# A row gate moved from the last combine into the expert stage, and the last combine's weighted sum moved to diagonal products on TensorE

## The chip, the cores and the metric

The kernel runs on one NeuronCore of a Trainium2 chip. Its engines are TensorE (PE in the profile; PEld is its weight load), VectorE (DVE), ScalarE (ACT), GpSimd (POOL) and SyncE (SP), with 16 DMA engines that their queues share: q1 is SP's queue, q10 ACT's, q0 GpSimd's. The time is that of one execution on the device in microseconds, and comparisons take the median of several runs. The kernel before took 2774.67, 2778.38 and 2775.13 us: a median of 2775.13.

## The reference

Two transformer blocks follow each other, over 512 tokens of width D = 1024, in float32. The change touches only the end of the second: its experts and its last norm. For every token the router has chosen K2 = 2 experts with two shares; an expert is a gated layer (silu(x·w_gate) · (x·w_up), then ·w_down). With g the block's gate row (1024 numbers, the same for all tokens), what is computed is

```
total = share0 * y[expert 0] + share1 * y[expert 1]
x     = ALPHA2 * x + g * total
out   = (x - mean(x)) / sqrt(var(x) + 1e-5) * gain + bias
```

## The kernel before

The program is a chain of stages; each engine has its own instruction stream, and semaphores join the streams. Two stages at the end matter.

**The second experts** (`second_expert_blocks`). Rows are sorted by expert into blocks of 32 rows; 40 blocks make 10 tiles of four (Q = 4), and an overflow loop takes at least one more. The weights of a turn (3 MB) go through six slots, and SP issues their loads as slots come free. A block goes through three products on TensorE, in an order written out: `first(at+2)`, `join(at+1)`, `second(at)`. DVE copies the first product's sums out of PSUM (`keep_sums`), ACT makes the silu, DVE multiplies (`activate`) and transposes (`turn_act`), and ACT copies the second product into the buffer `y` (`keep_y`, L2463). `y` holds two tiles. After a tile's fourth block ACT issues four DMAs that store the tile to `slot_rows` in DRAM (L2467, 128 KB each); the copy of the first block two tiles later waits until they have landed. At the same tile boundary TensorE transposes the rows of the tile after next (`turn_tile`, L2340), and ACT scales them into `turned` with eight activations (`keep_rows`, L2445), behind its four DMA issues. The next silu stands behind all that in ACT's stream.

**The last combine** (`combine_last`). GpSimd issues eight gathers of 128 rows x 4 KB (four pairs, one for each tile t of 128 tokens). Per tile ACT scales the first row of the pair (`halve`, L2686), DVE adds the second (L2720), multiplies by the gate row (L2728), adds the residual and takes the sum (L2729), and makes the mean (L2731). ACT squares and sums (L2694) and takes the root (L2697); DVE makes the reciprocal (L2712) and a shift (L2724); ACT normalizes (L2703), DVE multiplies by `gain` (L2716), GpSimd adds `bias` (L2680), and SP stores the tile (L2660). DVE begins the next tile before it finishes one. The last tile is finished by DVE alone, in two halves (L2738, L2744), and stored in halves (L2663). SP loads the gate row at the start, `gain` and `bias` when the first pair has landed. TensorE has nothing to do in this stage.

Of the kernel before, what the change touches and what calls it, by code (L numbers as in the profile page):

```python
# [2238 lines left out]
def second_expert_blocks(core, k, r, rows, y_rows, args, by_rank, ranks, tiles):  # L2239
# [23 lines left out]
    with buffers(core, gu=[P, HELD, 2, DC * FF2], down=[P, HELD, fk * D], rows=[P, 2, D], turned=[P, 2, DC, P],  # L2263
                 mods=[P, 2, DC], scale=[P, DC], sums=[P, 2, 2 * FF2], sil=[P, 2, FW], act=[P, FW], act_turned=[P, 2, fk, RB], y=[P, 2, Q, YW],
                 slot_ids=[P, 1, I32]) as b, \
# [172 lines left out]
        def _(act):  # L2438
# [18 lines left out]
            def keep_y(at):  # L2457
                t, q = at // Q, at % Q
                act.wait_ge(s.used, done["second", at])
                if q == 0 and t >= 2:  # L2460

                    act.wait_ge(y_stored[t % 2], 16 * Q * (t // 2))
                act.copy(b.y[:, t % 2, q], psum[:, 2 + at % 2, 0:YW]).then_inc(s.y_kept, 1)  # L2463
                if q == Q - 1:
                    act.wait_ge(s.y_kept, at + 1)
                    for g in range(Q):
                        act.dma_start(y_rows[t * P:(t + 1) * P, g * YW:(g + 1) * YW].rearrange("(q r) n -> r q n", r=RB),  # L2467
                                      b.y[g * RB:(g + 1) * RB, t % 2]).then_inc(y_stored[t % 2], 16)

            act.dma_start(b.mods[:], k.rows2[0:1, 3 * D:5 * D].rearrange("o (a p k) -> (o p) a k", a=2, k=DC))\  # L2470
                .then_inc(s.mods_loaded, 16)
            act.wait_ge(s.scaled, 1)
# [3 lines left out]
            for at in range(n):  # L2476
                if at + 1 < n:
                    silu(at + 1)
                keep_y(at)
                if at % Q == Q - 1 and at // Q + 2 < tiles:  # L2480
                    keep_rows(at // Q + 2)
            more = over_count(act)
            with act.Fori(0, more) as i:
# [14 lines left out]
                act.wait_ge(s.slots_free, i * 2 + 4)  # L2498

                act.wait_ge(s.y0_stored, i * (16 * Q) + 16 * Q * (tiles // 2))  # L2500
                act.sem_inc(s.taken, 1)
                act.copy(b.y[:, 0, 0], psum[:, 2, 0:YW]).then_inc(s.y_kept, 1)
# [10 lines left out]
        def _(dve):  # L2513
# [13 lines left out]
            dve.wait_ge(s.mods_loaded, 16)  # L2527
# [3 lines left out]
            for at in range(n):  # L2531
# [13 lines left out]
                turn_act(at % 2)  # L2545

            more = over_count(dve)
            with dve.Fori(0, more) as i:

                dve.wait_ge(s.act_ready, i + n)  # L2550
                dve.wait_ge(s.slots_free, i * 2 + 3)
                dve.sem_inc(s.taken, 1)
                keep_sums(0)
                activate(i + n, 0)

                dve.wait_ge(s.y_kept, i + n)
                dve.sem_inc(s.taken, 1)
                turn_act(0)

# [79 lines left out]
def combine_last(core, k, r, y_rows, gain, bias, out):  # L2639
# [3 lines left out]
    with buffers(core, got=[P, TX, K2, D], total=[P, TX, D], junk=[P, D], gate=[P, D], gain=[P, D], bias=[P, D],  # L2643
                 sums=[P, TX], means=[P, TX], squares=[P, TX], roots=[P, TX], rates=[P, TX], shifts=[P, TX],
                 eps=[P, 1], warm=[P, 1]) as b, \
            stage(core, "last", "gate_loaded", "gain_loaded", "bias_loaded", "eps_set", "warmed", "halved", "summed",
                  "squared", "rooted", "rated", "scaled", "gained", "tile_done", "half_done", "vector_step", "stored",
                  pool_dma=("pair0", "pair1", "pair2", "pair3")) as (block, s):
# [4 lines left out]
        def _(sync):  # L2653
            sync.dma_start(b.gate[:], on_all(k.rows2[0:1, 5 * D:6 * D])).then_inc(s.gate_loaded, 16)
            sync.wait_ge(pair[0], 16 * K2)
            sync.dma_start(b.gain[:], on_all(gain)).then_inc(s.gain_loaded, 16)
            sync.dma_start(b.bias[:], on_all(bias)).then_inc(s.bias_loaded, 16)
            for t in range(last):
                sync.wait_ge(s.tile_done, t + 1)
                sync.dma_start(out_rows[t], k.x[:, t]).then_inc(s.stored, 16)  # L2660
            for h in range(2):
                sync.wait_ge(s.half_done, h + 1)
# [5 lines left out]
        def _(pool):  # L2668
# [8 lines left out]
            pool.wait_ge(s.bias_loaded, 16)  # L2677
            for t in range(last):
                pool.wait_ge(s.gained, t + 1)
                pool.tensor_tensor(k.x[:, t], b.total[:, t], b.bias[:], ALU.add).then_inc(s.tile_done, 1)  # L2680

        @block.scalar
        def _(act):
            def halve(t):
                act.wait_ge(pair[t], 16 * K2)
                act.activation(b.got[:, t, 0], b.got[:, t, 0], ACT.Copy, scale=r.gates[:, t, 0:1]).then_inc(s.halved, 1)  # L2686
# [3 lines left out]
            halve(0)  # L2690
            halve(1)
            for t in range(TX):
                act.wait_ge(s.summed, t + 1)
# [5 lines left out]
                if t + 2 < TX:  # L2699
                    halve(t + 2)  # L2700
                if t < last:
                    act.wait_ge(s.rated, t + 1)
                    act.activation(b.total[:, t], k.x[:, t], ACT.Identity, scale=b.rates[:, t:t + 1],  # L2703
                                   bias=b.shifts[:, t:t + 1]).then_inc(s.scaled, 1)

        @block.vector
        def _(dve):
            step = Steps(dve, s.vector_step)

            def rate(t):  # L2710
# [3 lines left out]
            def times_gain(t):  # L2714
                dve.wait_ge(s.scaled, t + 1)
                dve.tensor_tensor(b.total[:, t], b.total[:, t], b.gain[:], ALU.mult).then_inc(s.gained, 1)  # L2716

            for t in range(TX):
                dve.wait_ge(s.halved, t + 1)
                step(dve.scalar_tensor_tensor(out=b.total[:, t], in0=b.got[:, t, 1], scalar=r.gates[:, t, 1:2],  # L2720
                                              in1=b.got[:, t, 0], op0=ALU.mult, op1=ALU.add))
# [668 lines left out]
```

## Time and profile before

| what | us |
|---|---|
| three runs | 2774.67, 2778.38, 2775.13 (median 2775.13) |
| the profiled execution's own time | 2774.38 |
| its span on the core | 2772.2 |
| second experts, 40 blocks and the overflow block | 2564 to 2731 |
| last combine | 2731 to 2772.2 |

The page's first part gives busy time by engine: PE 2178.7 us (79% of the span), DVE 1039.0, ACT 717.4, POOL 269.8. These are averages over many stages with different limits, so both stages are read from their own stretches. In a timeline a row is start, duration, engine, line, operation, output<-inputs and shapes; brackets give the idle time of the engine ahead of it and what ended it. A name with q (ACTq, SPq) is the engine's sequencer issuing DMAs. PEclk is the clock granted to TensorE: 1.00 is its higher level of 2.4 GHz, 0.50 its lower of 1.2 GHz.

### The profile page before, as it was taken

Reading aid. Unit: us, or ns where it says so; the run is one execution under the profiler, and the core shown is the slowest. Engines: PE = TensorE matmul, PEld = TensorE weight load, DVE = VectorE, ACT = ScalarE, POOL = GpSimd, SP = SyncE. Lnnn points to the kernel's source line nnn. Section 1 sums busy time; section 2 is a strip of 40 time slices with the busy share of each in tenths; the row PEclk is TensorE's granted clock in tenths of the full one; section 3 lists DMA queues with packets and bytes.
Section 4 is the critical chain, followed back from the end, with each engine's and each line's share of the span. In section 5 each row is a group of like instructions: output and inputs, shape, how many; then the busy total and the mean of one; then the engine's idle time right before and its main releaser. Section 6 shows DMA issues by size and latency. Waiting matters only on the chain. (4 is left out here: it accounts for less than half of the span.)

```text
span 2772.2 us, 44293 instructions
## 1 busy us (share of the span) xinstructions
PE 2178.7 (79%) x18412; PEld 1264.9 (46%) x18412; DVE 1039.0 (37%) x1853; ACT 717.4 (26%) x1765; POOL 269.8 (10%) x226
## 2 busy tenths in 40 slices
PE   4979789749889989889888845999299668393792
PEld 2955256533333433333333313889166448382340
DVE  2225465433222322222222206222666564535234
ACT  3223445211111111011110102212566513412332
POOL 0000000000000000000000002000298112000002
PEclk8989789869999999999999976999699888695896
DMA  5346610248999999999999955220000000201994
GB/s 211 107 186 223 273 51 11 97 181 340 422 421 420 420 422 421 421 422 420 422 421 421 419 233 183 93 77 16 6 1 1 1 0 1 107 30 47 405 419 181
DMA packets 145517, 620.52 MB, mean 224 GB/s; under 512 B 33253, under 2 KB 63973, under 8 KB 92073
## 3 DMA queue, kind: packets, MB, share of 16 engines
q1 hardware_dynamic: 117240, 572.35, 50.9%
q0 software_dynamic: 8064, 29.36, 2.8%
q10 hardware_dynamic: 20016, 16.02, 1.8%
q8 instruction: 145, 2.38, 0.4%
q14 instruction: 52, 0.42, 0.0%
HBM read 584.37 MB, written 33.32 MB: 223 GB/s over the span
## 5 line engine op out<-in xcount | busy, mean ns | idle before, releaser
L2043 PE MATMUL psum<-w,x 128*32 128x512 f32 x5184 | 617.7, 624 | 130.3 <-DMA w<-in_w_mlp 105.5
L2043 PEld LDWEIGHTS psum<-w,x 128*32 128x32 f32 x5184 | 164.8, 113 | 527.1 <-issue 354.4
L731 PE MATMUL psum<-high 128*128 128x512 f32 (+3 forms) x832 | 292.7, 352 | 36.6 <-DVE low L753 36.6
L2199 DVE TENSOR_TENSOR u<-psum,x 128x512 f32<-128x512 f32 x81 | 56.0, 692 | 702.8 <-PE psum L2043 702.8
L2052 PE MATMUL psum<-w,act_turned 128*32 128x256 f32 x5184 | 297.0, 381 | 3.8 <-DVE act_turned L2208 3.5
L731 PE MATMUL psum<-high,low 128*128 128x512 f32 (+3 forms) x832 | 291.9, 351 | 0.0
L731 PE MATMUL psum<-low,high 128*128 128x512 f32 (+3 forms) x832 | 291.8, 351 | 0.0
L2052 PEld LDWEIGHTS psum<-w,act_turned 128*32 128x32 f32 x5184 | 169.3, 111 | 157.1 <-issue 60.1
L753 DVE TENSOR_TENSOR low<-weight_slots,high 128x1024 fp32r<-128x1024 f32 (+3 forms) x84 | 89.3, 1067 | 291.9 <-ACT high L747 291.5
L731 PEld LDWEIGHTS psum<-high 128*128 128x128 f32 x832 | 160.3, 193 | 57.7 <-ACT high L747 37.4
L731 PEld LDWEIGHTS psum<-high,low 128*128 128x128 f32 x832 | 160.0, 192 | 20.2
L731 PEld LDWEIGHTS psum<-low,high 128*128 128x128 f32 x832 | 159.9, 192 | 20.1
L2140 ACT ACTIVATE sig<-glu 128x256 f32<-128x256 f32 x81 | 34.5, 426 | 499.7 <-DVE glu L2200 499.6
L747 ACT CAST high<-weight_slots 128x1024 fp32r<-128x1024 f32 (+3 forms) x84 | 77.0, 921 | 316.8 <-PE psum L731 309.0
L2131 ACT ACTIVATE x<-psum,cols,scale1f 128x128 f32<-128x128 f32 x160 | 58.1, 470 | 207.6 <-PE psum L2043 172.5
L2014 POOL DMA_INDIRECT x<-token_rows,slot_token x20 | 19.0, 949 | 899.8 <-PE psum L2034 876.0
L344 PE MATMUL psum<-weight_slots,mix 128*32 128x512 f32 x384 | 61.6, 784 | 55.1 <-DMA weight_slots<-in_w_ada 32.0
L1125 ACT ACTIVATE weight_slots<-psum,shifts 128x768 f32<-128x768 f32 x96 | 86.7, 903 | 66.3 <-DVE shifts L1177 66.3
L1176 DVE TENSOR_REDUCE peaks<-psum 128x1 f32<-128x768 f32 x96 | 91.6, 954 | 26.3 <-PE psum L1045 25.9
L2148 ACT COPY x<-psum 128x256 f32<-128x256 f32 x80 | 29.8, 373 | 240.7 <-DMA slot_rows<-x 155.3
L2354 PE MATMUL psum<-gu,turned 128*32 128x512 f32 x656 | 81.7, 616 | 10.0 <-ACT turned L2490 6.2
L1056 PE MATMUL psum<-ident,weight_slots 128*128 128x128 f32 x576 | 85.2, 278 | 4.1 <-ACT weight_slots L1125 3.6
(484 smaller groups left out, 2874.3 us busy)
## 6 DMA issues: line engine op xcount, KB each, us to landing
w<-in_w_mlp SPq DMA_DIRECT2D x192, 2048.0 KB, 28.9
weight_slots<-in_w_ada SPq DMA_DIRECT2D x12, 2048.0 KB, 10.9
weight_slots<-in_w_mod SPq DMA_DIRECT2D x12, 2048.0 KB, 11.1
weight_slots<-in_w_in SPq DMA_DIRECT2D x9, 2048.0 KB, 8.3
gu<-in_w_gate SPq DMA_DIRECT2D x16, 1024.0 KB, 27.3
gu<-in_w_up SPq DMA_DIRECT2D x16, 1024.0 KB, 29.3
down<-in_w_down SPq DMA_DIRECT2D x16, 1024.0 KB, 29.4
weight_slots<-in_w_out SPq DMA_DIRECT2D x6, 2048.0 KB, 11.1
```

Of the source, the lines that this page charges most:

```text
L344: mm = pe.matmul(out[c * 32:(c + 1) * 32], self.c[:, which, kp * self.KP + i, :], rows[:, i, c * BANK:(c + 1) * BANK], start=kp == 0 and i ...
L731: mm = pe.matmul(psum[:, p.group % 8, 0:p.width], *p.operands(x, weights[:, n % 2], u * QK_ + kc, kc), start=p.first and u == 0 and kc == ...
L747: act.copy(w.high[:, n % 2, :, 0:chunks[j].source.shape[2]], piece(j, u)).then_inc(s.high_made, 1)
L753: dve.tensor_tensor(w.low[at], piece(j, u), w.high[at].bitcast(F32), ALU.subtract).then_inc(s.low_made, 1)
L1056: mm = pe.transpose(turned_ps[j % 2][:, t * P:(t + 1) * P], probs[head % 2][:, t, j * P:(j + 1) * P], k.ident[:])
L1125: act.activation(probs[c][:, t], rows_ps[t % 2], ACT.Exp, scale=scale, bias=b.shifts[:, c, t:t + 1], accum_out=b.sums[:, c, t:t + 1]).then ...
L1176: step(dve.tensor_reduce(b.peaks[:, c, t:t + 1], rows_ps[t % 2], AX, ALU.max))
L2043: mm = pe.matmul(psum[g * RB:(g + 1) * RB, bank, :], b.turned[:, kc, q * RB:(q + 1) * RB], w[:, i, g * BANK:(g + 1) * BANK], start=kc == 0 ...
L2052: mm = pe.matmul(psum[g * RB:(g + 1) * RB, 2 + parity, 0:YW], b.act_turned[:, parity, kc, :], w[:, i, g * YW:(g + 1) * YW], start=kc == 0, ...
L2131: ins = act.activation(b.turned[:, m, :], psum[:, 4 + m // 4, (m % 4) * P:(m % 4 + 1) * P], ACT.Identity, scale=k.scale1f[:, m:m + 1], bia ...
L2199: step.reach(dve.tensor_tensor(b.u[:], psum[:, bank, :], b.bias[:], ALU.add), s.biased, at + 1)
L2354: mm = pe.matmul(psum[g * RB:(g + 1) * RB, bank, :].rearrange("p (a n) -> p a n", a=2), b.turned[:, half, kc, q * RB:(q + 1) * RB], b.gu[: ...
```

## The change

In the expert stage the gate row is loaded into a new buffer `gate` by four more DMAs on ACT's queue. DVE instead of ACT moves the second product out of PSUM, and multiplies it by the gate there; the wait for the stored tile goes with it from ACT to DVE. The four store issues of a tile come behind `keep_rows` and no longer ahead of it. The same two edits are made in the overflow loop.

In the last combine ACT makes eight diagonal 128x128 matrices from the identity and the shares. TensorE multiplies the gathered rows by them and sums both in PSUM: 16 products of 128x128 by 128x512. DVE adds the residual straight from PSUM, and does `gain` and `bias` with two three-operand instructions. `halve`, the gate's multiplication, the shift, ACT's normalizing and GpSimd's addition are gone. `gain` and `bias` are loaded at the start of the stage, and the gate row isn't.

```diff
@@ second_expert_blocks, ACT
-            def keep_y(at):
...
-                act.copy(b.y[:, t % 2, q], psum[:, 2 + at % 2, 0:YW]).then_inc(s.y_kept, 1)
-                if q == Q - 1:
-                    act.wait_ge(s.y_kept, at + 1)
...
+            def store_y(t):
+                act.wait_ge(s.y_kept, (t + 1) * Q)
...
+            for g in range(Q):
+                act.dma_start(b.gate[g * RB:(g + 1) * RB],
+                              on_all(k.rows2[0:1, 5 * D + g * YW:5 * D + (g + 1) * YW], RB)).then_inc(s.mods_loaded, 16)
...
-                keep_y(at)
-                if at % Q == Q - 1 and at // Q + 2 < tiles:
-                    keep_rows(at // Q + 2)
+                if at % Q == Q - 1:
+                    if at // Q + 2 < tiles:
+                        keep_rows(at // Q + 2)
+                    store_y(at // Q)
@@ second_expert_blocks, DVE
+            def keep_y(at):
+                t, q = at // Q, at % Q
+                dve.wait_ge(s.used, done["second", at])
+                if q == 0 and t >= 2:
+                    dve.wait_ge(y_stored[t % 2], 16 * Q * (t // 2))
+                dve.tensor_tensor(b.y[:, t % 2, q], psum[:, 2 + at % 2, 0:YW], b.gate[:], ALU.mult).then_inc(s.y_kept, 1)
...
                 turn_act(at % 2)
+                if at:
+                    keep_y(at - 1)
@@ combine_last
-            sync.dma_start(b.gate[:], on_all(k.rows2[0:1, 5 * D:6 * D])).then_inc(s.gate_loaded, 16)
-            sync.wait_ge(pair[0], 16 * K2)
...
-                pool.tensor_tensor(k.x[:, t], b.total[:, t], b.bias[:], ALU.add).then_inc(s.tile_done, 1)
+        @block.tensor
+        def _(pe):
+            for t in range(TX):
+                pe.wait_ge(s.spread_out, t + 1)
+                pe.wait_ge(pair[t], 16 * K2)
+                for j in range(K2):
+                    for c in range(D // BANK):
+                        mm = pe.matmul(psum[:, 2 * t + c, :], b.shares[:, t, j], b.got[:, t, j, c * BANK:(c + 1) * BANK],
+                                       start=j == 0, stop=j == K2 - 1)
+                mm.then_inc(s.shared, 1)
...
+                    ins = act.activation(b.shares[:, t, j], k.ident[:], ACT.Copy, scale=r.gates[:, t, j:j + 1])
...
+                step(dve.scalar_tensor_tensor(out=k.x[:, t], in0=k.x[:, t], scalar=ALPHA2, in1=sums_ps[:, t],
+                                              op0=ALU.mult, op1=ALU.add, accum_out=b.sums[:, t:t + 1]))
```

ACT's stream at a tile boundary of the expert stage, before: the fourth silu of a tile, the copy, the stores, the eight scalings, the next silu.

```order
L2455 ACTIVATE sil<-psum 128x64
L2463 COPY y<-psum 128x256
L2467 DMA slot_rows<-y 32x4x256 x4
L2445 ACTIVATE turned<-psum,mods,scale 128x128 x8
L2455 ACTIVATE sil<-psum 128x64
L2463 COPY y<-psum 128x256
```

ACT's stream after, from the start of the stage through the first boundary.

```order
L2463 DMA mods<-rows 128x2x8
L2466 DMA gate<-rows 32x256 x4
L2445 ACTIVATE turned<-psum,mods,scale 128x128 x8
L2455 ACT_TABLE_LOAD
L2455 ACTIVATE sil<-psum 128x64
L2445 ACTIVATE turned<-psum,mods,scale 128x128 x8
L2455 ACTIVATE sil<-psum 128x64 x4
L2445 ACTIVATE turned<-psum,mods,scale 128x128 x8
L2460 DMA slot_rows<-y 32x4x256 x4
L2455 ACTIVATE sil<-psum 128x64 x4
```

The copies have left ACT, and the four stores (now L2460) stand between the eight scalings and the next silu.

DVE's stream in the expert stage, one block, before:

```order
L2515 COPY sums<-psum 128x512
L2519 TENSOR_TENSOR act<-sil,psum 128x64
L2524 STREAM_TRANSPOSE act_turned<-act 128x64
L2515 COPY sums<-psum 128x512
```

and after, where the product with the gate stands behind the transposition and ahead of the next block's copy of sums:

```order
L2507 COPY sums<-psum 128x512
L2511 TENSOR_TENSOR act<-sil,psum 128x64
L2516 STREAM_TRANSPOSE act_turned<-act 128x64
L2525 TENSOR_TENSOR y<-psum,gate 128x256
L2507 COPY sums<-psum 128x512
```

DVE's stream in the last combine, one inner tile, before:

```order
L2720 SCALAR_TENSOR_TENSOR total<-got,gates 128x1024
L2712 RECIPROCAL rates<-roots 128x1
L2724 TENSOR_TENSOR shifts<-means,rates 128x1
L2728 TENSOR_TENSOR total<-total,gate 128x1024
L2729 SCALAR_TENSOR_TENSOR x,sums<-x,total 128x1024
L2731 TENSOR_SCALAR means<-sums 128x1
L2716 TENSOR_TENSOR total<-total,gain 128x1024
```

and after:

```order
L2724 SCALAR_TENSOR_TENSOR x,sums<-x,psum 128x1024
L2726 TENSOR_SCALAR means<-sums 128x1
L2717 RECIPROCAL rates<-roots 128x1
L2719 SCALAR_TENSOR_TENSOR x<-scaled,rates,bias 128x1024
L2732 SCALAR_TENSOR_TENSOR scaled<-x,means,gain 128x1024
```

Four instructions of 1024 columns have become three, and the reciprocal and the L2719 behind it belong to the tile before.

## Rows read from the trace of the kernel before

**Rows 1.** Two stretches: start:end, length, busy us by engine, PEclk, DMA share, GB/s.

```profile
2600.00:2650.00 50.00, 48.76 (x660) 22.46 (x653) 16.95 (x48) 20.19 (x64) 2.95 (x4) 1.00 1.02 419
2740.00:2772.00 32.00, 0.00 (x0) 0.00 (x0) 27.62 (x33) 13.22 (x19) 11.93 (x5) 0.50 0.44 174
```

**Rows 2.** The chain of waits in the last combine: start, us, piece.

```profile
2733.24 5.82 DMA got<-slot_rows,dest
2751.50 1.99 DVE shifts L2724
```

**Rows 3.** Timeline of the last combine: the last tile on DVE.

```profile
2761.78 1.23 DVE L2729 SCALAR_TENSOR_TENSOR x<-x,total 128x1024 f32<-128x1024 f32 x1
2763.05 0.15 DVE L2731 TENSOR_SCALAR means<-sums 128x1 f32<-128x1 f32 x1
2764.26 1.28 DVE L2738 SCALAR_TENSOR_TENSOR total<-x,means,gain 128x1024 f32<-128x1024 f32 x1
2765.57 0.17 DVE L2712 RECIPROCAL rates<-roots 128x1 f32<-128x1 f32 x1
2765.77 3.18 DVE L2744 SCALAR_TENSOR_TENSOR x<-total,rates,bias 128x512 f32<-128x512 f32 x2
```

**Rows 4.** GpSimd's additions there: count, ns min/median/max, first and last start.

```profile
L2680 POOL TENSOR_TENSOR x<-total,bias x3: 3236/3315/3315, 2750.2 to 2764.4; 128x1024 f32<-128x1024 f32 x3
```

**Rows 5.** The output's five stores, L2660 and L2663.

```profile
DMA to landing us min/median/max: 2.6/2.6/2.8
```

**Rows 6.** The first layer's combine: additions without (L2628) and with a PSUM operand (L2623).

```profile
L2628 DVE SCALAR_TENSOR_TENSOR total<-got,gates,total x12: 1283/1285/1285, 1669.1 to 1696.6; 128x1024 f32<-128x1024 f32 x12
L2623 DVE SCALAR_TENSOR_TENSOR total<-got,gates,psum x4: 1280/1281/1281, 1667.8 to 1691.9; 128x1024 f32<-128x1024 f32 x4
```

**Rows 7.** Timeline: f32 products of 512 columns that begin after idle time.

```profile
1663.86 13.99 PE L2605 MATMUL psum<-bias,spread_turned 32*128 32x512 f32 x16 [10.97 <-DMA bias<-in_b_mlp]
2205.21 5.43 PE L3031 MATMUL psum<-weighted,b_rows 128*128 128x512 f32 x8 [5.70 <-POOL weighted L3008]
...
2207.93 0.33 PEld L3031 LDWEIGHTS psum<-weighted,b_rows 128*128 128x128 f32 x1 [0.52 <-issue]
2208.76 0.19 PEld L3031 LDWEIGHTS psum<-weighted,b_rows 128*128 128x128 f32 x1 [0.50 <-issue]
```

**Rows 8.** A stretch after L495's 32 transpositions began at 2521.28; columns as in rows 1.

```profile
2526.00:2528.00 2.00, 1.34 (x11) 1.10 (x10) 1.43 (x2) 1.37 (x2) 0.00 (x0) 0.96 1.05 311
```

**Rows 9.** TensorE's waits, 2576 to 2712: us in total, times, longest.

```profile
PE psum L2370 <- DVE act_turned L2524: 2.7, 5, 1.0
```

**Rows 10.** The weight load's waits, 2596 to 2712.

```profile
PEld psum L2370 <- DVE act_turned L2524: 5.6, 10, 1.3
```

**Rows 11.** Timeline: a tile boundary of the expert stage, and the stage's end.

```profile
2609.49 1.05 PE L2370 MATMUL psum<-down,act_turned 128*32 128x256 f32 x16
2610.47 1.15 PE L2340 MATMUL psum<-ident,rows 128*128 128x128 f32 x8
2611.01 2.02 ACTq L2467 DMA_DIRECT2D slot_rows<-y  x4
2613.13 2.90 ACT L2445 ACTIVATE turned<-psum,mods,scale 128x128 f32<-128x128 f32 x8 [2.15 <-issue]
2616.42 0.37 ACT L2463 COPY y<-psum 128x256 f32<-128x256 f32 x1 [0.27 <-DMA slot_rows<-y]
2703.19 1.88 PE L2354 MATMUL psum<-gu,turned 128*32 128x512 f32 x13 [0.46 <-DMA gu<-in_w_up]
```

**Rows 12.** ACT's sequencer at a silu's wait, and the activations ahead of it.

```profile
L2454 ACTq EVENT_SEMAPHORE  x1: 17/17/17, 2600.4 to 2600.4; - x1
L2445 ACT ACTIVATE turned<-psum,mods,scale x8: 450/468/490, 2600.2 to 2602.6; 128x128 f32<-128x128 f32 x8
```

**Rows 13.** DVE products of 128x256 out of PSUM, by line.

```profile
L1194 DVE TENSOR_TENSOR q<-psum,shares 128x256 f32<-128x256 f32 x16 | 6.8, 425 | 8.8 <-PE psum L1074 8.8
```

**Rows 14.** ACT's DMA queue, 2615 to 2675: packets, MB, share of 16 engines.

```profile
q10 hardware_dynamic: 2653, 2.42, 11.7%
```

More of the change, by code:

```diff
@@ L2558, in _ @@
                 turn_act(0)
+                dve.wait_ge(s.slots_free, i * 2 + 4)
+                dve.wait_ge(s.y0_stored, i * (16 * Q) + 16 * Q * (tiles // 2))
+                dve.sem_inc(s.taken, 1)
+                dve.tensor_tensor(b.y[:, 0, 0], psum[:, 2, 0:YW], b.gate[:], ALU.mult).then_inc(s.y_kept, 1)
 def combine(core, k, name, r, y_rows, rows, top, alpha, bias=None, x_rows=None):
@@ L2642, in combine_last @@
     half = D // 2
[L2643 to L2648, printed above, removed]
+    psum = core.psum
+    sums_ps = psum[:, :, :].rearrange("p (t c) n -> p t (c n)", t=TX)
+    with buffers(core, got=[P, TX, K2, D], shares=[P, TX, K2, P], scaled=[P, 2, D], junk=[P, D], gain=[P, D], bias=[P, D],
+                 sums=[P, TX], means=[P, TX], squares=[P, TX], roots=[P, TX], rates=[P, TX], eps=[P, 1], warm=[P, 1]) as b, \
+            stage(core, "last", "rows_loaded", "eps_set", "warmed", "spread_out", "shared", "averaged", "squared",
+                  "rooted", "finished", "vector_step", "stored", pool_dma=("pair0", "pair1", "pair2", "pair3")) as (block, s):
         pair = [s.pair0, s.pair1, s.pair2, s.pair3]
@@ L2698, in _ @@
                                bias=b.eps[:, 0:1]).then_inc(s.rooted, 1)
[L2699 to L2704, printed above, removed]
         @block.vector
@@ L2708, in _, with finish @@
             step = Steps(dve, s.vector_step)
-            def rate(t):
+            def finish(t):
                 dve.wait_ge(s.rooted, t + 1)
                 step(dve.reciprocal(b.rates[:, t:t + 1], b.roots[:, t:t + 1]))
-            def times_gain(t):
-                dve.wait_ge(s.scaled, t + 1)
-                dve.tensor_tensor(b.total[:, t], b.total[:, t], b.gain[:], ALU.mult).then_inc(s.gained, 1)
+                for at in (slice(0, half), slice(half, D)) if t == last else (slice(0, D),):
+                    dve.scalar_tensor_tensor(out=k.x[:, t, at], in0=b.scaled[:, t % 2, at], scalar=b.rates[:, t:t + 1],
+                                             in1=b.bias[:, at], op0=ALU.mult, op1=ALU.add).then_inc(s.finished, 1)
@@ L2735, in _ @@
-                if t:
-                    times_gain(t - 1)
-            dve.wait_ge(s.summed, TX)
-            step(dve.scalar_tensor_tensor(out=b.total[:, last], in0=k.x[:, last], scalar=b.means[:, last:TX],
-                                          in1=b.gain[:], op0=ALU.add, op1=ALU.mult))
-            rate(last)
-            dve.wait_ge(s.bias_loaded, 16)
-            for h in range(2):
-                at = slice(h * half, (h + 1) * half)
-                dve.scalar_tensor_tensor(out=k.x[:, last, at], in0=b.total[:, last, at], scalar=b.rates[:, last:TX],
-                                         in1=b.bias[:, at], op0=ALU.mult, op1=ALU.add).then_inc(s.half_done, 1)
+                dve.wait_ge(s.shared, t + 1)
@@ L2748, in expert_layer @@
+                step(dve.scalar_tensor_tensor(out=b.scaled[:, t % 2], in0=k.x[:, t], scalar=b.means[:, t:t + 1],
+                                              in1=b.gain[:], op0=ALU.add, op1=ALU.mult))
+            finish(last)
 def expert_layer(core, k, args, which):
```

60 lines of the change are left out of this document (19 added, 41 removed).

## The prediction, made before the changed kernel ran

> **What bounds the kernel now.** I read the stretches of both stages first, because busy shares of the whole span mix stages with other limits. Through the expert stage TensorE is busy 48.8 of 50 us while the DMA engines stand at 1.02 of full and move 419 GB/s [rows 1]: two engines lie close together, and which one decides is seen at the end of the stage. There the last tile's first product waits 0.46 us for a weight load [rows 11]. So TensorE is ahead of the weights by then, and DMA bytes set the end. The last combine is another matter: TensorE does nothing, and DVE is busy 27.6 of 32 us [rows 1]. The chain of waits there is the first gathered pair, which lands 5.82 us after its second issue, at 2739.06, and then DVE almost without a gap [rows 2].
>
> Part of that DVE time is no work. The shift of 128x1 lasts 1.99 us [rows 2]; most of that is waiting. It ends at 2753.49, and GpSimd's addition, begun at 2750.2 and 3.24 long [rows 4], ends at 2753.4. The first half of the last tile's finish is hit as well: both halves together take 3.18 us [rows 3] where 1024 columns take 1.28. GpSimd's three additions begin at 2750.2 to 2764.4 [rows 4], two periods of 7.1 us: that is DVE's period for a tile.
>
> **The last combine, step by step.** Removed for each tile are one DVE instruction of 1024 columns, the shift with its stall of 1.8, ACT's halving and normalizing, and GpSimd's addition; added are four products of TensorE and a PSUM operand.
>
> *When the first pair lands.* Gain and bias (1 MB) are now requested ahead of it where 0.5 MB of gate row was. At the 419 GB/s of rows 1 another 0.5 MB is 1.25 us if it all stands in front; nothing if the gathers are held by their own latency. I take 0.5, so 2739.55; bounds 0 and 1.5.
>
> *TensorE, tile 0.* The trace has no such products in this stage, so I bound them. An f32 product leaves two records: L2605's loop issues 8 and the trace has 16 [rows 7]. At the lower clock a record of 512 columns comes every 0.85 us (2207.93 to 2208.76 is 0.83, 13.99 / 16 is 0.87), at the higher one every 0.427, half of it. TensorE will have idled 12 us and starts at the lower clock. When does it rise? In L3031, which has the same shape, the weight load shrinks from 0.33 to 0.19 at 2208.76, 3.5 us after the start [rows 7]. L495's transpositions began at 2521.28, and the clock stands at 0.96 from 2526 on [rows 8], so it rose 4.7 after the start at the latest. But L2605, with 32 rows instead of 128, ran 14 us at the lower pitch throughout [rows 7]. I take 4.2, nearer to L3031 whose form it is. With w us at the lower clock, eight records take 8 x 0.427 + w / 2 = 5.5, and 0.4 for the end of the pipeline and the semaphore: L3031's first eight show 5.43 where this gives 5.17. x(0) starts at 2745.5. Bounds: 5.2 + 0.3 with w = 3.5, 6.8 + 0.4 at the lower clock.
>
> *The later tiles.* TensorE needs 3.4 for each and can run ahead: x(1) starts at 2748.95, bound by TensorE. DVE's own period is the residual with its sum 1.27 (2761.78 to 2763.05), the mean 0.19, the reciprocal 0.20, the three-operand instruction with bias 1.2, and the one with gain, which waits for x of its own stream, 1.31 (2764.26 to 2765.57): 4.18 [rows 3]. It is longer than 3.4, so DVE decides: x(2) at 2753.1, x(3) at 2757.3. ACT's square and root of a tile lie beside it. The tail is 1.27 + 0.19 + 0.20 + 1.2 + 1.31, then 0.20 and two halves of 0.67 without GpSimd beside them: 5.7, so DVE ends at 2763.0 instead of 2768.95. The last store needs 2.6 to 2.8 to land [rows 5]; the core ends 3.25 after DVE now, as tile 2's 512 KB lie just ahead of the halves. That goes with GpSimd: 2765.65 instead of 2772.2, or -6.5.
>
> The residual reads PSUM in its second operand. With such an operand L2623 takes 1.280 us, without one L2628 takes 1.285 [rows 6]: no price. The Trainium skill (VectorE: DVE Perf Modes, section "The TRN2 errata — SBUF-src ops pay a fixed extra latency per instruction") gives 62 cycles more to an operation that reads PSUM; by that, an estimate of 0.06 us an instruction, four of them would be 0.26 against the change. The trace disagrees, and the sum goes by the rows.
>
> **The expert stage.** DVE gets 41 products of 0.43 us [rows 13], ACT loses as many copies of 0.37 [rows 11]. DVE is busy 17 of 50 us [rows 1], and the product stands in a gap in which DVE waits for the next first product, so it is hidden; if it isn't, it is 0.4 a block.
>
> At a tile boundary ACT now issues four DMAs (2.02 us), then scales rows from 2613.13 on [rows 11], and the silu behind comes late: TensorE's second product waits for it, 2.7 us over the stage by its own rows [rows 9] and 5.6 by those of the weight load [rows 10]; I count 4.3. After the change the scalings start as the transpositions end, 2.1 us after the boundary's second product began (2609.49, 2610.47 and 1.15), and end some 2.9 later, at 5. Do the four issues run beside them? They stand behind the scalings in the same stream. For it: the sequencer reached the wait of a silu at 2600.4, although eight activations stand ahead of it that ran to 2602.6 [rows 12]; so it runs ahead of its engine, and issues too should fit under the scalings. Then the stalls vanish. That is worth nothing, since DMA sets the end; taken as 0, at best -0.5 (the 0.46 of rows 11).
>
> Against it: the wait for the stored tile moves to DVE, where the copy of sums for the next block is queued behind the waiting product, and TensorE's join waits for that. ACT already waited 0.27 for a store [rows 11]. Queue q10 moved 2.42 MB in 60 us [rows 14], a tile of 0.52 MB in 12.9, and the boundaries come every 13.1; a store issued some 2.5 later lands that much later. I put about 2 us of stall on TensorE once, inside the 4.3 that went away. At the end of the stage the last copies may be held by a store by some 0.4, and the overflow block pays 0.06 more and a hop: +0.5 in sum. The gate's four DMAs at the start land some 3 us before the first rows are turned, and cost nothing. The upper bound is rival 1's.
>
> **Sum.** -6.5 + 0.5 = -6.0, from the profiled execution's own 2774.38 (its span 2772.2 and 2.2 around it): 2768.4. The median of the three runs lies 0.75 above the profiled one: 2769.1.
>
> **Rivals.** *Better:* the clock rises at 3.5, the first pair isn't later, and the expert stage gains its 0.5: 0.35 + 0.5 + 1.0 less, about 2767. For it L3031's rows speak; against it that the DMA is full.
>
> *Rival 1, DMA issues take ACT's time in turn.* If the four issues run only when the scalings are done, they end at 5 + 2 = 7 after the boundary's second product began. Its next one but one is due at 6.8 (a period of 2.8, and 4.0 with the transpositions), and takes some 0.9 from silu to the turned product: a stall of about 0.95, 0.4 more than now on the mean, eight times, 7.6 in place of 4.3. With the 2 us of stores that is +5.2 in the stage: -6.5 + 5.2, or 2773.8. For it speaks that a row of issues lasts 2 us on ACTq and that today's scalings do start behind them; against it rows 12. A store queue that falls behind ends in the same place: one us more than 13.1 a tile costs eight.
>
> *Rival 2, on the other side: TensorE stays at the lower clock.* As L2605 for 14 us. Then 32 records of 0.854 are 27.3 us, tile 3's products end at 2767, the tail of 5.7 and the store of 2.65 follow: the core ends at 2775.5, +3.3 with the expert stage's 0.5 behind, 2779.0. It decides from where TensorE's end passes 2763, which is where the clock rises only some 20 us after the start. For it is L2605, against it the two groups with 128 rows.
>
> **How the numbers follow.** The forecast has 0.50, and its own range is 2767.5 to 2771; better 0.13; rival 1 0.20; rival 2 0.10; 0.07 for worse, as both rivals together. This kernel's measurement can tell about 0.2%, 5.55 us, from no change: below 2769.6 is faster, above 2780.7 slower. Of the forecast some 0.32 lies below 2769.6; with the better case 0.45 are faster. Rival 1 and most of rival 2 lie within, with the rest of the forecast: 0.45. Slower: 0.10. The range goes from 2766 to 2777: it takes in rival 1 and leaves out rival 2 and the worst.
>
> **What would show it.** In the last stage the granted clock should go from 0.50 to 1.00 some 4 us into 16 products (32 records), the changed kernel's residual (its L2724) come every 4.2 from the second tile on, no DVE instruction of 128x1 last longer than 0.2, and the core end 2.6 behind DVE. In the expert stage the four issues on ACTq should start while the scalings run, the waits for act_turned fall under 2 us, and a wait for a weight load stand near 2703. A join that waits for sums behind a stored tile, or issues that begin only after the scalings, would speak for rival 1. The prediction is wrong if the first pair lands over 1.5 us later, or if TensorE, not DVE, sets the period.

## The result, and the profile after

The changed kernel took 2763.35 us, the median of seven executions (2758.89 to 2769.27), beside 2775.13 (2772.87 to 2780.58) for the kernel before: a ratio of 0.9956, 95% interval 0.9944 to 0.9969. That is 11.8 us less where 6.0 were forecast, and below the range (2766 to 2777). The profiled execution took 2765.43 with a span of 2763.7.

The stretches of the changed kernel, columns as in [rows 1]:

```profile
2600.00:2650.00 50.00, 50.00 (x676) 23.46 (x672) 23.02 (x66) 14.77 (x48) 3.75 (x4) 1.00 1.02 418
2700.00:2712.00 12.00, 10.18 (x127) 4.74 (x128) 4.26 (x12) 0.67 (x3) 0.00 (x0) 0.86 0.90 371
2738.00:2742.00 4.00, 4.00 (x5) 1.47 (x5) 0.00 (x0) 0.00 (x0) 1.30 (x2) 0.50 1.03 420
2742.00:2752.00 10.00, 10.00 (x25) 4.46 (x24) 7.50 (x11) 3.07 (x6) 0.00 (x0) 1.00 0.33 135
```

In the expert stage DMA still moves 418 GB/s, DVE is busy 23 us instead of 17 and ACT 15 instead of 20. In the last combine (from 2729.4) TensorE now works, first at 0.50, and at 1.00 from 2742 on. Its timeline:

```profile
2729.99 0.94 POOL L2678 DMA_INDIRECT got<-slot_rows,dest  x1 [43.32 <-POOLq L168]
2737.65 16.14 PE L2691 MATMUL psum<-got,shares 128*128 128x512 f32 x32 [12.92 <-DMA got<-slot_rows,dest]
2741.19 0.34 PEld L2691 LDWEIGHTS psum<-got,shares 128*128 128x128 f32 x1 [0.52 <-issue]
2742.04 0.19 PEld L2691 LDWEIGHTS psum<-got,shares 128*128 128x128 f32 x1 [0.51 <-issue]
2743.52 1.22 DVE L2724 SCALAR_TENSOR_TENSOR x<-x,psum 128x1024 f32<-128x1024 f32 x1 [18.10 <-PE psum L2691]
2747.03 1.22 DVE L2724 SCALAR_TENSOR_TENSOR x<-x,psum 128x1024 f32<-128x1024 f32 x1 [0.77 <-PE psum L2691]
2751.20 1.22 DVE L2724 SCALAR_TENSOR_TENSOR x<-x,psum 128x1024 f32<-128x1024 f32 x1
2755.36 1.22 DVE L2724 SCALAR_TENSOR_TENSOR x<-x,psum 128x1024 f32<-128x1024 f32 x1
2759.73 1.41 DVE L2719 SCALAR_TENSOR_TENSOR x<-scaled,rates,bias 128x512 f32<-128x512 f32 x2
```

The weight load shrinks at 2742.04, 4.4 us after TensorE's start (4.2 was taken). DVE's first residual follows 5.87 behind that start (5.95 was taken), and DVE's period is 4.17 (4.18). Both last halves take 1.41, where 3.18 stood in [rows 3]. So this chain lies close to the forecast, and neither of the two signs of being wrong that the prediction named came. The residual reads PSUM and takes 1.22 us where L2729 takes 1.23 without [rows 3]: the 62 cycles of the Trainium skill's page (VectorE: DVE Perf Modes, section "The TRN2 errata — SBUF-src ops pay a fixed extra latency per instruction") aren't seen here either.

A tile boundary of the expert stage, which answers to [rows 11]:

```profile
2609.09 0.46 ACT L2445 ACTIVATE turned<-psum,mods,scale 128x128 f32<-128x128 f32 x1 [1.70 <-PE psum L2340]
2609.11 0.32 ACTq L2460 DMA_DIRECT2D slot_rows<-y  x1
2609.45 0.45 ACT L2445 ACTIVATE turned<-psum,mods,scale 128x128 f32<-128x128 f32 x1
2609.47 0.45 ACTq L2460 DMA_DIRECT2D slot_rows<-y  x1
```

The four issues start while the eight scalings ahead of them still run: ACT's sequencer runs ahead, as [rows 12] had it. TensorE's, the weight load's and DVE's waits over the stage (us, times, longest):

```profile
PE psum L2354 <- DMA gu<-in_w_up: 5.4, 2, 3.2
PEld psum L2370 <- DVE act_turned L2516: 0.6, 2, 0.4
PEld psum L2363 <- DVE sums L2507: 2.8, 6, 0.6
DVE y L2525 <- DMA slot_rows<-y: 10.9, 5, 2.4
```

The 5.6 us of [rows 10] have become 0.6. DVE waits for stored tiles instead, 10.9 us at five boundaries from 2627 to 2677 us. Of that the join's weight load feels 2.8, never more than 0.6 at once; the prediction had put about 2. TensorE waits for weights near the end, since it was early:

```profile
2692.75 1.92 PE L2354 MATMUL psum<-gu,turned 128*32 128x512 f32 x16 [2.22 <-DMA gu<-in_w_up]
2701.75 3.25 PE L2354 MATMUL psum<-gu,turned 128*32 128x512 f32 x16 [3.19 <-DMA gu<-in_w_up]
```

Something else shows at the start of the stage. The first gather of rows and TensorE's first transposition of them, in the kernel before and then in the changed one:

```profile
2564.98 1.02 POOL L2319 DMA_INDIRECT rows<-token_rows,slot_token  x1 [17.50 <-DMA x<-x_rows]
2574.20 1.97 PE L2340 MATMUL psum<-ident,rows 128*128 128x128 f32 x8 [10.65 <-DMA rows<-token_rows,slot_token]
```

```profile
2562.04 1.91 ACTq L2466 DMA_DIRECT2D gate<-rows  x4
2562.28 1.01 POOL L2319 DMA_INDIRECT rows<-token_rows,slot_token  x1 [17.51 <-DMA x<-x_rows]
2572.22 1.97 PE L2340 MATMUL psum<-ident,rows 128*128 128x128 f32 x8 [11.37 <-DMA rows<-token_rows,slot_token]
```

From the gather's issue to the transposition it takes 9.22 us before and 9.94 after. Of the change only the gate row's four loads have run by then; the prediction had them cost nothing.

Two profiles can be cut at the instants at which SyncE clears the semaphores of a stage. "Ahead" is all that comes before the expert stage and is the same code in both:

| kernel | ahead | expert stage | last combine | time less span |
|---|---|---|---|---|
| before | 2564.3 | 167.0 | 40.8 | 2.2 |
| changed | 2561.6 | 167.7 | 34.3 | 1.7 |

The two stages give 0.7 - 6.5 = -5.8, close to the -6.0 forecast (+0.5 and -6.5). The two profiled executions differ by 9.0: 0.4 outside the span and 2.7 ahead of the change are left, and the medians differ by 11.8. Whether the rest belongs to the change is what the experiments had to tell.

### The profile page after: what moved, and what is told of

It is laid out like the page before. It is cut to its first block and busy times, and to the rows that moved or that the text cites. A ratio compares the mean times of both kernels' runs of the same rounds, so it can differ in the third digit from the quotient of the medians.

```text
span 2763.7 us, 44354 instructions
## 1 busy us (share of the span) xinstructions
PE 2195.8 (79%) x18444; PEld 1272.0 (46%) x18444; DVE 1042.9 (38%) x1886; ACT 698.0 (25%) x1725; POOL 259.7 (9%) x223
## 5 line engine op out<-in xcount | busy, mean ns | idle before, releaser
L731 PEld LDWEIGHTS psum<-high 128*128 128x128 f32 x832 | 160.3, 193 | 58.3 <-ACT high L747 37.9
## 6 DMA issues: line engine op xcount, KB each, us to landing
weight_slots<-in_w_ada SPq DMA_DIRECT2D x12, 2048.0 KB, 10.9
```

The source lines that it names most:

```text
L731: mm = pe.matmul(psum[:, p.group % 8, 0:p.width], *p.operands(x, weights[:, n % 2], u * QK_ + kc, kc), start=p.first and u == 0 and kc == ...
```

## The experiments

Theory S: the change is worth about 6 us and what exceeds it is scatter. Rival R: it is worth some 12.

**The changed kernel three times more, and the kernel before once more.** No edit.

after_again: 

> The changed kernel once more. Theory S (the two stages alone: the last combine takes 6.5 us less and the expert stage 0.7 more in the two profiles, and the rest of the measured -11.8 us is scatter that the stages ahead have in common with the kernel before, the clock of TensorE in them above all): about -6 us against the kernel before on the same chip, its profile -6.5 from the start of the last combine and within 1 of +0.7 in the expert stage. Theory R (the gain is real, and the expert stage gains some 5 us in an ordinary execution, which the one profile of before doesn't show): about -12 us.

before_again: 

> The kernel before, once more, as a control. Both theories: 0 within 2 us of the kernel before in the same rounds. Its profile gives the expert stage and the last combine a second time: S expects 167 and 40.8 us again within 1, R an expert stage some 5 us longer than the 167.1 of the first profile. The first stages, whose code is the same in all four kernels, show by how much executions differ ahead of the expert stage: S expects 3 us and more.

after_third: 

> The changed kernel a third time. Theory S (the change is worth 5.8 us in its two stages, and the first measurement's -11.8 is scatter of the stages ahead): -3 to -9 us against the kernel before in these rounds, and about -6 over all rounds taken together; in its profile the expert stage 167.7 to 168.4 and the last combine 34.3. Theory R (the change is worth some 12 us): -12 here.

after_fourth: 

> The changed kernel a fourth time, for the cause of the miss. Theory S (worth 6 us, the first measurement's -11.8 is scatter ahead of the two stages): between -3 and -9 us against the kernel before in these rounds, and all rounds together stay within 1 us of -6.5. Theory R (worth some 12): -12 here. Its profile: expert stage 167.3 to 168.4, last combine 33.8 to 34.4, the start of the expert stage anywhere from 2559 to 2571.

| rounds | changed: n, median, mean | before: n, median, mean | difference of means, 95% |
|---|---|---|---|
| first | 7, 2763.35, 2763.3 | 7, 2775.13, 2776.2 | -12.9 ± 3.8 |
| with before_again | 12, 2769.69, 2767.4 | 47, 2772.04, 2772.5 | -5.1 ± 3.5 |
| third | 12, 2769.25, 2769.3 | 35, 2774.24, 2774.9 | -5.7 ± 3.5 |
| fourth | 12, 2768.05, 2768.2 | 29, 2772.72, 2772.2 | -4.0 ± 3.0 |
| all | 43, 2768.28, 2767.5 | 118, 2773.19, 2773.4 | -5.9 ± 1.8 |

The intervals are 1.96 standard errors of the differences, worked out from the single times. In each later set alone the ratio was 0.9984 to 0.9987, with an interval that reaches 1 (0.9969 to 1.0002 in the third); before_again stood at 1.0007 (0.9995 to 1.0018), with an expert stage of 167.1 and a last combine of 40.7. R falls: three sets show nothing near -12; all together stand at -5.9, and the three later ones alone, without the set that raised the question, at -4.9 ± 1.9. Single executions of either kernel spread over 20 us (2757.58 to 2778.02 the changed one, 2760.95 to 2786.14 the one before).

Where the spread arises is seen ahead of the expert stage. In 17 profiles (15 of them with the same code up to there, two with products added by steady and steady_warm, below) it began at 2555.3 to 2571.2 us, and single stages of unchanged code differ: one from 203 us on took either 60.5 or 65.3, one near 330 us from 33.5 to 37.9, and one from 595 us on from 1056.7 to 1062.8. In the first of these the stretch 220 to 230 us of the kernel before, and then of the run without GpSimd's additions (below), whose code is the same there:

```profile
220.00:230.00 10.00, 10.00 (x60) 8.05 (x59) 6.51 (x7) 0.58 (x1) 2.40 (x3) 0.72 1.05 357
```

```profile
220.00:230.00 10.00, 10.00 (x52) 6.00 (x51) 7.03 (x10) 3.90 (x5) 1.06 (x2) 1.00 1.05 372
```

TensorE is busy throughout in both, at a mean granted clock of 0.72 and of 1.00. In the second stage it is the end of the modulation products; the kernel before, then before_again:

```profile
358.68 1.06 PE L350 MATMUL psum<-mix,ones 1*32 1x512 f32 x8
359.67 1.95 PE L358 MATMUL psum<-pick,mix 128*128 128x8 f32 x16
```

```profile
360.10 1.93 PE L350 MATMUL psum<-mix,ones 1*32 1x512 f32 x8
361.96 3.58 PE L358 MATMUL psum<-pick,mix 128*128 128x8 f32 x16
```

The same products take 1.8 times as long in the second. There TensorE had waited 3.00 us for the weights of the products just ahead of them, where it was 1.34 in the first, and the granted clock stands at 0.72 instead of 1.00 in 356 to 360 us. In the third stage, whose shortest and longest cases are both the changed kernel, the clock acts by way of the DMA. The stretches from 30 to 40 us and from 70 to 80 us into it, in the first profile and then in after_third:

```profile
622.50:632.50 10.00, 10.00 (x132) 4.03 (x124) 5.31 (x12) 0.85 (x3) 0.00 (x0) 1.00 1.00 414
662.50:672.50 10.00, 10.00 (x128) 3.94 (x124) 2.48 (x5) 0.49 (x2) 0.00 (x0) 1.00 0.66 205
```

```profile
618.70:628.70 10.00, 10.00 (x92) 2.96 (x88) 3.56 (x8) 0.42 (x1) 0.00 (x0) 0.84 1.00 416
658.70:668.70 10.00, 10.00 (x128) 4.02 (x124) 2.79 (x6) 0.79 (x2) 0.00 (x0) 1.00 0.40 107
```

The loads of weights wait for slots that TensorE frees. At 0.84 it got through 92 product records instead of 132, the load that waited longest for a slot was issued 76.6 us into the stage instead of 74.0, and ahead of that the DMA stood half idle (0.40 and 0.66). That is 2.7 of the 6.1 us. So the clock is shown in the rows of these three stages; for the whole spread it isn't. Over all executions time and mean granted clock go together (correlation -0.70 in the 43 of the changed kernel, -0.60 in the 111 of before whose clock is on record).

**Each half alone.** last_only joins the old expert stage to the new last combine (the gate is multiplied nowhere), experts_only the new expert stage to the old last combine (it is multiplied twice).

last_only: 

> The last combine of the changed kernel with the expert stage of before; the gate row is multiplied nowhere, which this kernel leaves out. S: -6.5 us, as the last combine is the whole gain. R: -6.5 as well, half of the whole. A third theory, L (any change of the program moves the stages ahead of it, for example by the place of its instructions): more than -6.5, some -9 to -12, with the difference ahead of the expert stage in its profile.

experts_only: 

> The expert stage of the changed kernel with the last combine of before, so that the gate is multiplied twice. S: +0.7 us, between -0.5 and +2. R: -5 us. L: some -3 to -6, ahead of the expert stage.

last_only: 2765.95, ratio 0.9973 (0.9961 to 0.9985), last combine 34.7 and expert stage 166.9. experts_only: 2772.92, ratio 1.0002 (0.9991 to 1.0013), 40.9 and 168.4. The gain is the last combine; the expert half alone gains nothing. Ahead, both profiles were slower than the first one of before (2569.6 and 2571.2), and the expert half gained none of the 3 to 6 that L gave it, so L falls with R.

**GpSimd's additions.** This run and the three that are called warm_last, stores_first and three_y below were executed once each (2764.86, 2770.61, 2764.95 and 2766.81 us, beside 2775.15 for the kernel before) and are read by their stages alone. In the kernel before:

```diff
-            for t in range(last):
-                pool.wait_ge(s.gained, t + 1)
-                pool.tensor_tensor(k.x[:, t], b.total[:, t], b.bias[:], ALU.add).then_inc(s.tile_done, 1)
...
```

SP stores each of these tiles as soon as DVE has multiplied it by `gain`.

> The kernel before without GpSimd's three additions of the bias in the last combine (tiles 0 to 2 leave the bias out and are stored as they are). Theory G (DVE's stalled shifts and first half wait for GpSimd's addition, as in the prediction): the shifts fall to 0.16, DVE's period from 7.1 to 5.3 us, the last half to 0.7, and the last combine from 40.8 to about 35 us (1.83 + 1.82 + 1.84 less, and 0.6 at the tail). The diagonal products would then be worth only some 0.5 us of the 6.5. Rival (the shift waits for something else, ACT's root or a semaphore): 40.8 stays.

The last combine took 34.9. The shift and the finish of the last tile on DVE:

```profile
2748.16 0.16 DVE L2720 TENSOR_TENSOR shifts<-means,rates 128x1 f32<-128x1 f32 x1
2753.47 0.16 DVE L2720 TENSOR_TENSOR shifts<-means,rates 128x1 f32<-128x1 f32 x1
2758.79 1.42 DVE L2740 SCALAR_TENSOR_TENSOR x<-total,rates,bias 128x512 f32<-128x512 f32 x2
```

The 1.99 of [rows 2] is 0.16, the period 5.3. So taking GpSimd out is worth 5.9 us: 5.4 by the two shifts and the first half that no longer stall, 0.8 at the tail behind DVE, less 0.2 for a first pair that came later. All the rest of the new last combine is worth the 0.6 from 34.9 to 34.3, with the bias now added by DVE. The Trainium skill (GPSIMD Engine Reference, section "1. Specifications") has GpSimd's access to SBUF shared with VectorE and in contention with DVE instructions that have two SBUF inputs; the trace agrees for the shift and the half, which both have two, with the 1.8 us that two of the three shifts lost. An instruction with two such inputs that was under way when the addition began wasn't slowed, as the kernel before shows:

```profile
2749.99 1.28 DVE L2720 SCALAR_TENSOR_TENSOR total<-got,gates 128x1024 f32<-128x1024 f32 x1
2750.23 3.24 POOL L2680 TENSOR_TENSOR x<-total,bias 128x1024 f32<-128x1024 f32 x1 [7.86 <-DVE total L2716]
```

(The run leaves three bias additions undone, which DVE in the changed kernel does.)

**Store issues ahead of the scalings; a third buffer of stored tiles.** In the changed kernel, the first:

```diff
+                    store_y(at // Q)
                     if at // Q + 2 < tiles:
                         keep_rows(at // Q + 2)
-                    store_y(at // Q)
```

stores_first: 

> The changed kernel with the four store issues ahead of the scalings again, as in the kernel before. Theory D (weight loads set the end of the expert stage, so TensorE's stalls at the tile boundaries cost nothing): TensorE's waits for act_turned come back, some 4 us in sum, and the stage stays at 167.7 within 0.5. Rival (TensorE sets the end): 3 to 5 us more, 171 to 173.

The second turns y=[P, 2, ...] into y=[P, 3, ...], t % 2 into t % 3, adds a semaphore for the third buffer and counts `scaled` on another.

three_y: 

> The changed kernel with a third buffer of stored tiles, so that DVE doesn't wait for a store. Theory Y (the 0.7 us that the expert stage became longer are DVE's waits for stores, 10.9 us in five places in the profile): these waits go, and the stage falls from 167.7 to 167.0. Theory D (weight loads set the end): the waits go and the stage stays at 167.7 within 0.2.

Stage: 168.0 and 168.3; the same stage unaltered had 167.3 to 168.4 in the four profiles of the changed kernel and in experts_only, so neither edit shortened it (three_y's lies outside the 0.2 that theory D gave it, and inside this scatter). The waits did move, in stores_first and then in three_y:

```profile
PEld psum L2370 <- DVE act_turned L2516: 5.3, 10, 1.4
DVE y L2525 <- DMA slot_rows<-y: 1.1, 1, 1.1
```

```profile
PE psum L2355 <- DMA gu<-in_w_up: 4.1, 2, 2.7
DVE y L2527 <- PE psum L2371: 1.6, 3, 0.9
```

With stores first the stalls at the boundaries are back, and cost nothing; with a third buffer DVE waits for no store, and that gains nothing either. So neither TensorE's stalls nor DVE's waits set the end; with the DMA at 418 GB/s and TensorE waiting for weights, weight loads are what is left, though no run moved fewer bytes.

Theory Y's 0.7 must come from elsewhere, and the gate's loads are there in all 13 profiles of the new expert stage. In these the stage's first product begins 15.45 to 15.71 us after the stage and the last load of weights lands after 150.9 to 151.3; in the four without the loads it is 14.67 to 14.94 and 149.9 to 150.3. So the stage is late by that much from its start on. That the loads do it is not shown by a run of its own, as none took them alone away.

**TensorE's clock in the last combine.** The changed kernel with products of no use, here 24, in warm_late 20 and in rows_early_warm 14:

```diff
+            for i in range(24):
+                pe.matmul(psum[:, 7, 0:P], k.ident[:], k.ident[:], start=True, stop=True)
             for t in range(TX):
                 pe.wait_ge(s.spread_out, t + 1)
```

warm_last: 

> The changed kernel with 24 products of the identity by itself (128x128 by 128x128) on TensorE ahead of the first pair, in the 8 us in which it waits. Theory C (the lower clock at the start of the 32 records costs half of the time to its rise, 4.4 us in the profile of the changed kernel): the clock is at 1.00 as the first pair lands, its eight records take 3.4 instead of 5.6, and the last combine goes from 34.3 to 32.1 us. Rival (the clock falls again in the gap before the first pair, or the products are held by something else than the clock): 34.3 stays.

The first issue, the first pair and its first residual:

```profile
2736.01 0.94 POOL L2678 DMA_INDIRECT got<-slot_rows,dest  x1 [43.83 <-POOLq L168]
2745.01 7.53 PE L2693 MATMUL psum<-got,shares 128*128 128x512 f32 x17 [1.58 <-DMA got<-slot_rows,dest]
2748.71 1.22 DVE L2726 SCALAR_TENSOR_TENSOR x<-x,psum 128x1024 f32<-128x1024 f32 x1 [17.26 <-PE psum L2693]
```

DVE's first residual came 3.70 us after the first pair instead of 5.87, as expected. But the pair itself landed 9.0 after its first issue instead of 7.6, and the last combine took 33.5 and not 32.1. The gathers' queue moved as much as in the changed kernel, 0.63 and 0.77 MB in the two stretches of 2 us that begin 4 us into the stage (0.64 and 0.78 there); single gathers took 6.2 to 7.6 us to land instead of 6.3 to 6.5. So their bytes as a whole weren't held up. Next the rows were moved behind the gathers (SP waits for eps_set ahead of them):

warm_late: 

> The changed kernel with 20 products of the identity ahead of the first pair in the last combine, and gain and bias requested only when the first pair's gathers are issued. Theory C: the eight records of tile 0 take 3.7 us up to DVE's first residual as in the run with 24 products, and the first pair lands 7.0 us after its first issue instead of 7.6, since 1 MB less stands ahead of it: the last combine takes 34.3 - 2.2 - 0.6 = 31.5 us. Rival (the products themselves hold the gathers up, as the 9.0 us of that run may say): 33.5.

A miss: 36.2, for the first pair landed only 10.0 after its first issue, and TensorE's gap before it grew to 3.8 us, behind which the clock fell again (1.00 up to 2738, 0.61 from 2738 to 2740):

```profile
2727.77 0.94 POOL L2679 DMA_INDIRECT got<-slot_rows,dest  x1 [43.39 <-POOLq L168]
2737.81 15.67 PE L2694 MATMUL psum<-got,shares 128*128 128x512 f32 x32 [3.83 <-DMA got<-slot_rows,dest]
2743.21 1.22 DVE L2727 SCALAR_TENSOR_TENSOR x<-x,psum 128x1024 f32<-128x1024 f32 x1 [20.06 <-PE psum L2694]
```

The queues between 2733.2 and 2735.2 (packets, MB, share of 16 engines) say why the pair is late: the rows, on q1, took most of the DMA, and the gathers, on q0, got 0.12 MB.

```profile
q1 hardware_dynamic: 137, 0.51, 74.5%
q0 software_dynamic: 32, 0.12, 16.8%
```

The median of 2768.80 (ratio 0.9987, 0.9970 to 1.0004) is no gain.

**Filling the waits ahead.** Eight such products behind each of eight modulation products (steady), and this with warm_late's edits (steady_warm).

steady: 

> The changed kernel with eight products of the identity by itself behind each of eight modulation products (first stage, and the later one at 326 to 366 us), where TensorE otherwise waits some 3 us for the next 2 MB of weights. Theory K (executions differ because the clock of TensorE falls in those waits in some of them): the first stage lasts 38.7 us and the later one 33.8 in every execution, so its profile is at the best of the earlier ones, and the median of its rounds lies 1 to 3 us below the changed kernel's. Rival (the waits for the weights themselves differ): both stages stay as scattered, and the median stays or rises by the added work.

steady_warm: 

> Both of these in one kernel. Theories K and C: the sum, 4 to 6 us below the changed kernel on the median and some 10 to 12 below the kernel before, with a last combine of 31.5. Rivals: no more than 1 below the changed kernel.

2765.89 (ratio 0.9970, 0.9956 to 0.9984) and 2767.25 (0.9976, 0.9962 to 0.9991), beside 2769.25 for the changed kernel in the same rounds: not to be told apart from it. The last combine of steady_warm took 36.3, the miss of warm_late over again. The later stage was at its shortest in both (33.5 and 33.6), but so it was without filling (33.6 in after_third); the first stage took 40.0 and 42.7, not the 38.7 expected. Theory K's remedy isn't shown.

**The rows loaded early.** Gain and bias come at the end of SP's stream in the expert stage:

```diff
+            for to, row in norm:
+                sync.dma_start(to[:], on_all(row)).then_inc(s.rows_landed, 16)
+            sync.wait_ge(s.rows_landed, 32)
...
```

rows_early: 

> The changed kernel with gain and bias loaded at the end of the expert stage, while its overflow block runs and the DMA queues lie idle, and kept in buffers of their own. Theory P (in the last combine 1 MB of rows stands ahead of the first pair, whose bytes begin to flow only 4 us after the stage's start): the first pair lands 5.2 us after its first issue instead of 7.6, and the last combine falls from 34.3 to 31.9; the expert stage stays within 167.3 to 168.5. Rival (the gathers are held by their own latency): 7.0 at least, 33.7.

rows_early_warm: 

> The same, with 14 products of the identity on TensorE ahead of the first pair. Theories P and C: the clock is up as the pair lands, DVE's first residual follows 3.7 us behind it instead of 5.9, and the last combine takes 29.7. Rival H (the products on TensorE make the first pair land later, as it did by 1.3 us with 24 of them): 31.

Last combine 33.4 and 31.2. The first pair of rows_early_warm and its first residual:

```profile
2730.11 0.94 POOL L2679 DMA_INDIRECT got<-slot_rows,dest  x1 [44.45 <-POOLq L168]
2736.81 13.97 PE L2694 MATMUL psum<-got,shares 128*128 128x512 f32 x32 [1.64 <-DMA got<-slot_rows,dest]
2740.52 1.22 DVE L2727 SCALAR_TENSOR_TENSOR x<-x,psum 128x1024 f32<-128x1024 f32 x1 [14.92 <-PE psum L2694]
```

The pair lands 6.7 after its first issue in both: the rows cost 1.0 of the 2.4 expected, and what is left isn't theirs. The clock gives back 2.2 (3.71 instead of 5.9). The 31.2 is H's number, but not by its mechanism: 14 products don't hold the pair up, and what is missing from 29.7 is the size of the rows' term. Why the pair was late with 24 stays open, in a single execution. Times: 2764.47 (0.9974, 0.9955 to 0.9993) and 2764.53 (0.9971, 0.9953 to 0.9990), beside 2768.05 for the changed kernel, from which their means differ by -3.5 ± 4.1 and -3.5 ± 3.7: not to be told apart in total. By the profile's stages rows_early_warm has the best last combine, 3.1 us under the changed kernel's; but its expert stage took 168.9, above the 168.5 that was expected at most, so that 1.2 of the 3.1 stands against it there (rows_early: 167.5).

## Why the prediction was right or wrong

- **The step that failed is the base and the range**, not a term of the last combine. The prediction put -6.0 on a median of three runs and took 0.2% for what a measurement can tell. Its range held bounds of the change's own costs and none for the scatter ahead of it. The single times of the 118 executions of before have a standard deviation of 5.0 us, of the 43 of the changed kernel 5.1; a difference of two medians of a few runs can then miss by several us, and the first one did. All rounds show -5.9 ± 1.8, with medians of 2773.19 for the base and 2768.28 for the changed kernel, where 2769.1 was forecast. The rival "better" gave 2767 with every term at its best; nothing in it reached 2763.
- **How the first set came so low stays open.** Its -12.9 lies 8.0 beyond the -4.9 of the later sets, about three times the 2.7 that is one standard error for seven executions against seven, so independent draws from that scatter would seldom give it. Its seven executions of the changed kernel had a mean granted clock of 0.885, the later sets 0.882 to 0.883; what gave them that clock no run shows.
- **The last combine, -6.5:** measured -6.5 (40.8 to 34.3, and 34.3, 33.8, 34.3 in the repeats). The pair lands 7.6 after its first issue instead of 7.1 (+0.5 was taken). The core ends 2.5 behind DVE (2.6 was taken).
- **What the -6.5 is made of** was left in one chain. The run without GpSimd's additions sizes it: 5.9 goes with GpSimd, 5.4 of it by DVE's stalls, and 0.6 with the other edits. The later runs show what stands against them: 2.2 by the lower clock at the start and up to 1.0 by the rows ahead of the first pair.
- **The expert stage, +0.5:** measured +0.7 (167.7; 167.3 to 168.4 over all profiles of that stage unaltered, 166.9 to 167.4 of the old one). The number came close by luck. The issues run beside the scalings, the stalls went and were worth nothing, and DVE's waits for stores (10.9) cost TensorE little, all as forecast. But the 0.4 that was put on a store at the end of the stage isn't there, as DVE's last wait for one stands at 2677 us; and the gate's loads, put at nothing, come with a start that is 0.7 later. Rival 1 was wrong in its first part, and the run with stores first, in which 5.3 us of stalls cost nothing, speaks against its price too.
- **Rival 2** (lower clock throughout) fell with the rows at 2742.
- **Not foreseen:** the time outside the span is 0.4 less in every kernel with either half of the change (1.7 to 1.8 instead of 2.1 to 2.2). Its cause wasn't tried.

## What to carry to other kernels

Price a change from its own stage, and ask of every short instruction that takes long which other engine ends at that instant: a 128x1 shift of 2 us on DVE was GpSimd's addition, and removing that was nine tenths of the gain. Before giving a range, ask how far executions of the same kernel differ ahead of the change; where that is more than the gain, compare the stage's length in several profiles, which here repeats within 0.6 us for the last combine and 1.1 for the expert stage, and pool many runs for the total. Stalls in a stage whose end another resource sets can be removed or brought back for nothing.

## What the runs showed of the hardware

- Executions of the same code differ by 4.8 us in one stage, with another granted clock (a mean of 0.72 or 1.00 in the same 10 us of it), and by up to 6.1 us in another, where 10 us at 0.84 instead of 1.00 were followed by a DMA that moved 107 instead of 205 GB/s 40 us later.
- A short instruction of DVE that began during GpSimd's addition lasted until its end (1.98 and 1.99 us instead of 0.16); one of 1024 columns that had begun 0.24 us ahead of it took its 1.28 us.
- Being early isn't free for the clock: in the changed kernel TensorE waited 3.2 us for weights near the end of the expert stage, the products behind that wait took 3.25 us instead of 1.92, and the clock stood at a mean of 0.86 in 2700 to 2712, where the kernel before kept 1.00.
- With fourteen products of no use ahead of a wait of 1.6 us the clock stayed up and 2.2 us came back; behind a wait of 3.8 us it fell to 0.61.
- With 1 MB of rows requested behind the first gathers these landed later (10.0 us after the first issue) than with the rows ahead of them (7.6), and the rows moved 0.51 MB in 2 us in which the gathers got 0.12.
- Four small loads at the start of a stage (the gate row) came with gathered rows that were usable 0.7 us later (9.94 instead of 9.22 after their issue).
